# Reordered waits and loads around two stage boundaries of an encoder block: band biases, the plan of left-over blocks, and the first weight pieces

### What is the reference?

```python
x = rms_norm(h, attn_norm_g) @ w_in          # split in q, k, v and the latents
y_a = windowed_gqa(q, k, v, sink)            # scores + band bias, softmax with a sink logit
y_b = latent_attention(...)                  # 8 dense heads, 128-query blocks
h = h + concat([y_a, y_b]) @ w_out
m = rms_norm(h, ffn_norm_g)
top_logit, top_idx = lax.top_k(m @ router_w + router_b, 4)
# for each expert e, on the rows sent to it:
g = xb @ w_gate[e] + b_gate[e]
u = xb @ w_up[e] + b_up[e]
y = clamped_swiglu(g, u) @ w_down[e] + b_down[e]   # times the row's gate, added to h
```

### What was edited?

Four things are moved. In `attend`, VectorE's wait for the band biases and the sink goes from the start of the stage to the first banded unit. In `experts`, the plan is cut in three parts, which VectorE does behind turns 26, 27 and 28, with TensorE's matmuls for it ahead of turns 27 and 28; its constants and the masks are loaded after the sigmoids of turn 0. The two loads of gate and up biases go from ScalarE's queue to SyncE's, ahead of the weights. SyncE holds the third weight piece, and with it all later ones, until the rows of the first turn have been gathered.

```diff
+PLAN_AT = TURNS - 6
...
-                dve.wait_ge(const_in, 32)
                 take_meta(0)
...
                             w0, w1 = window(t)
+                            if n == MLA_HEADS:
+                                dve.wait_ge(const_in, 32)
...
             @block.sync
+                for i, name in enumerate(("b_gate", "b_up")):
+                    sp.dma_start(biasT[:, :, i * FC:(i + 1) * FC], io[name].rearrange("p (e f) -> p e f", f=FC))\
+                        .then_inc(bias_in, 16)
                 for at in range(TURNS):
...
+                        if q == 2:
+                            sp.wait_ge(x_in, 16)
+                            sp.wait_ge(xb_in, 16)
                         load(at, c, e)
...
             @block.scalar
-                for i, name in enumerate(("b_gate", "b_up")):
-                    act.dma_start(biasT[:, :, i * FC:(i + 1) * FC], io[name].rearrange("p (e f) -> p e f", f=FC))\
-                        .then_inc(bias_in, 16)
-                act.dma_start(masks[:], io["masks"]).then_inc(masks_in, 16)
-                for dst, src in ((widths[:], ...), (block_no[:], ...), (row_no[:], ...), (tri[:], ...)):
-                    act.dma_start(dst, src).then_inc(plan_in, 16)
...
                     sigmoids(at, WIDTHS[at])
+                    if at == 0:
+                        act.dma_start(masks[:], io["masks"]).then_inc(masks_in, 16)
+                        for dst, src in ((widths[:], ...), (block_no[:], ...), (row_no[:], ...), (tri[:], ...)):
+                            act.dma_start(dst, src).then_inc(plan_in, 16)
                     results(at, at, at % 2)
...
             @block.vector
-                plan_left()
                 x_copies(0, 0)
...
                     if at + 1 < TURNS:
                         x_copies(at + 1, at + 1)
+                    if at == PLAN_AT:
+                        plan_blocks()
+                    elif at == PLAN_AT + 1:
+                        plan_past()
+                    elif at == PLAN_AT + 2:
+                        plan_rows()
...
             @block.tensor
-                pe.wait_ge(plan_in, 64)
-                pe.wait_ge(blocks_ready, 1)
-                # two matmuls, wait for past_ready, two matmuls
                 transpose_x(0, 0)
                 pe.wait_ge(hidden_zero, 1)
-                pe.wait_ge(left_ready, 1)
                 for at in range(TURNS):
+                    if at == PLAN_AT + 1:
+                        pe.wait_ge(blocks_ready, 1)
+                        # the first two of the same matmuls
+                    if at == PLAN_AT + 2:
+                        pe.wait_ge(past_ready, 1)
+                        # the other two
                     gate_up(at, at, WIDTHS[at], 0)
```

More of the change, by code:

```diff
@@ L1485, in _ @@
             def _(act):
-                for i, name in enumerate(("b_gate", "b_up")):
-                    act.dma_start(biasT[:, :, i * FC:(i + 1) * FC], io[name].rearrange("p (e f) -> p e f", f=FC))\
-                        .then_inc(bias_in, 16)
-                act.dma_start(masks[:], io["masks"]).then_inc(masks_in, 16)
-                for dst, src in ((widths[:], io["widths"][0:E, :]), (block_no[:], io["block_no"]),
-                                 (row_no[:], io["row_no"]), (tri[:], io["tri"][0:E, 0:E])):
-                    act.dma_start(dst, src).then_inc(plan_in, 16)
                 def sigmoids(b, width):
@@ L1512, in _ @@
                     sigmoids(at, WIDTHS[at])
+                    if at == 0:
+                        act.dma_start(masks[:], io["masks"]).then_inc(masks_in, 16)
+                        for dst, src in ((widths[:], io["widths"][0:E, :]), (block_no[:], io["block_no"]),
+                                         (row_no[:], io["row_no"]), (tri[:], io["tri"][0:E, 0:E])):
+                            act.dma_start(dst, src).then_inc(plan_in, 16)
                     results(at, at, at % 2)
@@ L1578, in x_copies, with plan_blocks @@
                                         spread(keep["g_ffn"][:], n), ALU.mult).then_inc(xb_out, 1)
-                def plan_left():
+                def plan_blocks():
                     dve.wait_ge(plan_in, 64)
@@ L1586, in plan_left, with plan_past @@
                     v.tensor_reduce(blocks[:], row_no[:], AX.X, ALU.add).then_inc(blocks_ready, 1)
+                def plan_past():
                     dve.wait_ge(blocks_summed, 1)
@@ L1594, in plan_left, with plan_rows @@
                     v.tensor_tensor(inside[:], inside[:], past[:], ALU.subtract).then_inc(past_ready, 1)
+                def plan_rows():
                     dve.wait_ge(past_summed, 1)
@@ L1706, in down @@
                         last.then_inc(yb_done, 1)
-                pe.wait_ge(plan_in, 64)
-                pe.wait_ge(blocks_ready, 1)
[L1710 to L1715, removed]
                 transpose_x(0, 0)
                 pe.wait_ge(hidden_zero, 1)
-                pe.wait_ge(left_ready, 1)
                 for at in range(TURNS):
+                    if at == PLAN_AT + 1:
+                        pe.wait_ge(blocks_ready, 1)
+                        nc.tensor.matmul(yb_bank[0:E, 0:1], tri[:], blocks[:], start=True, stop=True)
+                        nc.tensor.matmul(yb_bank[:, 1:2], ones[:], blocks[:], start=True, stop=True).then_inc(blocks_summed, 1)
+                    if at == PLAN_AT + 2:
+                        pe.wait_ge(past_ready, 1)
+                        nc.tensor.matmul(yb_bank[:, 64:64 + LEFT], ones[:], past[:], start=True, stop=True)
+                        nc.tensor.matmul(yb_bank[:, 128:128 + LEFT], offset[:].to_broadcast([E, P]), inside[:],
+                                         start=True, stop=True).then_inc(past_summed, 1)
                     gate_up(at, at, WIDTHS[at], 0)
```

### What does the profiler show before the change?

One profiled execution on the slowest core, in us unless ns is written; L12 is line 12 of the kernel. 1 busy time (PEld: TensorE's weight loads), 2 busy tenths in 40 slices (PEclk: granted clock), 3 DMA queues, 4 the chain that ended last, 5 costly groups with the idle time before them and its releaser, 6 DMA issues.

```text
span 2403.9 us, 36883 instructions
## 1 busy us (share of the span) xinstructions
PE 2267.3 (94%) x15236; PEld 1702.6 (71%) x15236; DVE 779.9 (32%) x2243; ACT 459.1 (19%) x1148; POOL 216.2 (9%) x248
## 2 busy tenths in 40 slices
PE   6999799999999639999999999999999999999997
PEld 3554466666666437788877887788788787887875
DVE  3555344454444412222222222222222222222221
ACT  2333334453444300000001000100000000100000
POOL 0000000000000110111111111111010000100000
PEclk9999799999999859999999999999999999999999
DMA  4000500000000196778887988799989989899881
GB/s 153 27 2 1 160 10 28 18 10 28 27 27 28 38 345 226 251 250 291 282 308 250 308 312 317 264 312 321 339 309 339 343 311 339 307 336 346 307 304 19
DMA packets 212010, 492.26 MB, mean 205 GB/s; under 512 B 24608, under 2 KB 28480, under 8 KB 211664
## 3 DMA queue, kind: packets, MB, share of 16 engines
q1 hardware_dynamic: 183888, 449.53, 51.2%
q0 software_dynamic: 16080, 38.27, 7.0%
q10 hardware_dynamic: 11872, 2.06, 0.5%
HBM read 464.59 MB, written 29.82 MB: 206 GB/s over the span
## 4 chain that ended last, share of the span: by engine, by line
PE 63%; ACTq 1%; DMA 1%; DVE 0%; issue 0%; POOL 0%; ACT 0%; POOLq 0%; DVEq 0%
PE gu_bank L1676 40%; PE ya_bank L1690 18%; PE yb_bank L1703 3%; PE xa_bank L1646 1%; ACTq L1489 1%; DMA tri_e<-in_tri 1%; PE xb_bank L1654 0%; ACTq L1487 0%; ACTq L1492 0%; POOL out_y L1425 0%; ACT y_rows L1503 0%; DVE y_rows L1561 0%; PE yb_bank L1713 0%; DVE xT L1577 0%; PE yb_bank L1711 0%
## 5 line engine op out<-in xcount | busy, mean ns | idle before, releaser
L1676 PEld LDWEIGHTS gu_bank<-xT,ring 128*128 128x128 f32 x8192 | 964.6, 191 | 15.7 <-issue 15.7
L1676 PE MATMUL gu_bank<-xT,ring 128*128 128x128 f32 (+10 forms) x8192 | 968.1, 281 | 1.0 <-DVE xT L1577 1.0
L1690 PE MATMUL ya_bank<-ring,hidden 128*128 128x512 f32 x1024 | 446.2, 594 | 0.0
L1690 PEld LDWEIGHTS ya_bank<-ring,hidden 128*128 128x128 f32 x1024 | 192.0, 190 | 230.0 <-issue 225.5
L1538 DVE TENSOR_SCALAR g_in<-gu_bank,bias_cur 128x128 f32<-128x128 f32 (+10 forms) x256 | 92.0, 359 | 683.7 <-PE gu_bank L1676 683.7
L1497 ACT ACTIVATE sig<-g_in 128x128 f32<-128x128 f32 (+10 forms) x256 | 81.0, 317 | 879.2 <-DVE g_in L1538 879.2
L1561 DVE TENSOR_TENSOR y_rows<-ya_bank,b_row 128x512 f32<-128x512 f32 x64 | 41.2, 686 | 383.1 <-PE ya_bank L1690 383.1
L484 PE MATMUL proj_bank<-w_in_sb,normT 128*128 128x512 f32 (+3 forms) x432 | 149.0, 499 | 13.5 <-DVE w_in_sb L369 12.7
L1425 POOL DMA_INDIRECT out_y<-y_rows,tab x32 | 51.9, 1620 | 960.9 <-ACT y_rows L1503 960.9
L1037 PE MATMUL score_bank<-mla_kT,mla_qT 96*128 96x512 f32 x256 | 137.2, 663 | 0.0
L1503 ACT ACTIVATE y_rows<-y_rows,tab 128x512 f32<-128x512 f32 x64 | 42.7, 714 | 478.2 <-DVE y_rows L1561 478.2
(11 more groups left out here) (243 smaller groups left out, 1732.4 us busy)
## 6 DMA issues: line engine op xcount, KB each, us to landing
ring<-in_w_gate SPq DMA_DIRECT2D x64, 2048.0 KB, 12.9
ring<-in_w_up SPq DMA_DIRECT2D x64, 2048.0 KB, 10.9
ring<-in_w_down SPq DMA_DIRECT2D x64, 2048.0 KB, 14.0
b_row<-in_b_down SPq DMA_DIRECT2D x32, 512.0 KB, 9.9
w_in_sb<-in_w_in SPq DMA_DIRECT2D x8, 592.0 KB, 9.0
xt<-in_x SPq DMA_DIRECT2D x8, 512.0 KB, 4.0
resid<-in_x SPq DMA_DIRECT2D x8, 512.0 KB, 4.3
out_y<-resid SPq DMA_DIRECT2D x8, 512.0 KB, 2.6
```

What stands on the lines that cost most here:

```text
L1676: last = nc.tensor.matmul(gu_bank[:, f % 2, i * 256:i * 256 + width], w[:, k, c * P:(c + 1) * P], xT[:, k, 0:width], start=(k == 0), stop= ...
L1690: last = nc.tensor.matmul(ya_bank[:, h, :], hidden[:, k, 0:P], w[:, k % 4, h * 512:(h + 1) * 512], start=(k == 0), stop=(k == FC - 1))
```

### What were the times without the change?

| | us |
|---|---|
| median of 3 runs | 2399.41 |
| lowest to highest | 2391.92 to 2402.0 |
| profiled execution, its own time | 2405.51 |
| its span | 2403.9 |
| PE busy | 2267.3 (94%) |
| DVE busy | 779.9 (32%) |
| last operation of `attend` on VectorE starts | 835.70 |
| plan's constants have landed (the last of the four loads, `tri_e`) | 877.55 |
| first gate/up matmul of the first turn starts | 885.76 |

### What was predicted before the run?

The prediction took TensorE to bound the kernel nearly everywhere and summed 2399.4 - 8 (attention's start) - 18.5 (experts' start) + 2 (plan's matmuls in later turns) = 2375 us, 8 in 10 between 2365 and 2386.

### Faster or slower?

The kernel now needs 1.3% less time.

| | before | after |
|---|---|---|
| median, us (4 runs each) | 2399.57 | 2366.19 |
| lowest to highest | 2391.92 to 2402.0 | 2364.12 to 2367.83 |
| span of the profiled execution | 2403.9 | 2362.4 |

The ratio is 0.9868, with a 95% interval of 0.9851 to 0.9885: 33.4 us less at the medians.

The account below looks back on a forecast made before the run.

Parts of the forecast that it names:

- TensorE bounds nearly everything, so only its idle stretches at the two starts count.: Whole kernel: TensorE bounds it nearly everywhere, so what counts is where it stands still at the start of attention and experts.
- The band wait is worth 8 us.: Start of attention: without VectorE's 15.68 us wait, first maxima and exponentials fall under the second unit's matmuls; about 8 us saved.
- The first gate/up matmul comes 18.5 us earlier, when the rows are there.: Start of experts: rows lie there at about 864.4 us, so that matmul comes at 867 us instead of 885.76.
- The first two pieces queue behind both bias loads and are there about 26 us behind the owners' table, just ahead of need.: Start of experts: both bias loads and 4 MB of weights at 350 GB/s end at about 862 us, just ahead of need.
- Weight pieces three and four, held until the rows are there, come in time for the second half of the first turn's gate/up matmuls.: First experts turn: asked for at 864 us, needed some 19 us into the turn, they should be there by 877.
- The plan costs some 2 us in late turns.: Late experts turns: the plan's matmuls come back between turns, some 2 us of TensorE; VectorE's part hides in its idle time.
- The sum, 2375 us.: Whole kernel: 2399.4 - 8 - 18.5 + 2 = 2375 us, 8 in 10 between 2365 and 2386.
- The fear that the tiny packets hold the first pieces and the gather for 20 us more: Start of experts: with that delay and held pieces missing their half turn by another 10 us, time is about 2405 us.

### Why the kernel became faster, and where the prediction was right and where it was off

**The main cause** is that TensorE no longer stands still at the start of the experts for small loads caught among large ones: 24.0 of the 33.4 us. From the last work of attention (VectorE's write of the owners' table, which says which expert has which turn) to the first gate/up matmul, called the boundary here, it took 50.1 us before and 26.1 us after. The 128 KB load of the up biases, in some 4,100 packets, took 36.2 us to land with some 10 MB of weights passing beside it, and 6.8 us ahead of them; the plan's constants, issued behind a load of masks whose issue held ScalarE's queue for 20.4 us, landed last of all. With the plan and its loads moved late alone the boundary still took 40.1 us, with TensorE waiting 9.5 us for the biases; with the bias loads moved ahead of the weights as well, 28.5 us; with the weights past the first two pieces held back too, 26.1 us. That is 10.0, 11.6 and 2.4 us in this order. The last two stand in for each other: with the plan late and the weights held, but the bias loads beside the first two pieces, the boundary took 27.9 us. The plan's place itself is worth next to nothing: put back in front of the first turn in the changed kernel, with its constants loaded at once on a free queue, it gave a boundary of 26.6 us and 2367.3 us in all, against 2366.2.

The Trainium skill says in "DMA: Bandwidth & Descriptors", section "Queues, rings and completion order", that a DMA engine takes the queues that have work for it in turn, a packet from each. By that rule a load cut into many small pieces is slowed for as long as weights are in the other queue. The runs agree as far as they go: with 4 MB beside it the second bias load landed in 17.7 us, with the unheld weights in 36.2, with none ahead of it in 6.8. The turns themselves are seen in no trace here, and no run changed the size of the packets.

**The second cause** is the wait for the band biases, 10.2 us. VectorE no longer waits at the start of attention for a load that only later units read. Moving this wait alone took the kernel from 2398.4 to 2389.5 us, and the first matmul for the second tile came 22.1 us behind attention's first matmul instead of 32.3.

Together with the plan's small matmuls, which cost 1.1 us in the turns, the sum is 10.2 + 24.0 - 1.1 = 33.1 us, and 33.4 us were measured at the medians.

The steps of the prediction:

- *TensorE bounds nearly everything, so only its idle stretches at the two starts count.* Right: from the first gate/up matmul on, the two kernels differ by 1.1 us in 1503.
- *The band wait is worth 8 us.* The mechanism was right and the term was too small: 10.2 us. The idle stretch gave 7.6 us. The other 2.6 us were nearly all the clock: before, the granted clock was 0.51, the 1.2 GHz level, in the 5 us behind the long idle stretch, and four score matmuls took 3.62 us; after, it was 1.00 and they took 1.88. The prediction had read the idle time and not what the matmuls behind it cost. The Trainium skill tells in "TensorE: Matmul & The Clock Gate", section "Part 1: The HAM clock gate (the "warmup" mystery)", of these two levels, the lower one after idle time; this trace agrees, 3.62 to 1.88 us being nearly a factor of two.
- *The first gate/up matmul comes 18.5 us earlier, when the rows are there.* The releaser was named rightly, and the term was mis-sized: 24.0 us. The step that failed is taking the issue time of the gather and its 7.6 us from the old trace, where all the traffic that the change holds back was still under way. The gather was issued 2.0 us sooner behind the owners' table (19.1 instead of 21.1 us): GpSimd stood 3.8 us instead of 6.4 between the last scatter into the slot table and the table's load, and then 0.6 us longer for that load. It landed in 4.5 us. Without the hold it took 7.4 us, near what was read. The prediction also named the plan as all that stood between the rows and the matmul. VectorE's wait for the biases, which ended at 873.0 us before, would have been next: with the plan late alone only 10.0 us were gained. That the whole term came is owed to the bias loads ahead of the weights, which the prediction had not counted as a gain.
- *The first two pieces queue behind both bias loads and are there about 26 us behind the owners' table, just ahead of need.* The order was right, the size was not: the second piece landed at 824.28 + 13.6 = 837.9 us, 20.6 us behind it, because the two bias loads, with no weights beside them, took 4.6 and 6.8 us, largely at the same time, where 7.1 us had been laid out for each in turn. The pieces never bound.
- *Weight pieces three and four, held until the rows are there, come in time for the second half of the first turn's gate/up matmuls.* Right: asked for at 841.14 us, and turn 0 ran its 256 gate/up matmuls in 40.6 us without a stop, the 40.9 of the kernel before.
- *The plan costs some 2 us in late turns.* It cost 1.1 us, nearly all of it the two pairs of small matmuls, 0.5 and 0.6 us, which do not wait for anything there.
- *The sum, 2375 us.* All three terms erred toward too small a gain, by 2.2, 5.5 and 0.9 us, so 2366.2 lies at the low end of the range of 2365 to 2386, 1.2 us inside it. The fear that the tiny packets hold the first pieces and the gather for 20 us more did not come true: the bias loads were through 7.9 us behind the owners' table.

The two profiled executions differ by 41.5 us, and 7.9 of them are not the change: four of five like tiles of attention ran at a lowered clock before and two after. With the plan put back early the slow tiles were back too, 350.8 us for five as in the kernel before, with the boundary's gain kept.

### What carries over to other kernels?

At the start of a stage, look at what small loads the first matmul waits for and at how many large loads are under way beside them: loads needed first go out first, and prefetches that are not needed for tens of us can wait until those have landed. When such traffic is taken away, the durations of the other small DMAs in that stretch fall as well, as the gather's did here, so the gain can be larger than their old times say. When one wait is taken away, look for the next one behind it. An idle stretch of TensorE can cost more than its length: read the clock and the duration of the matmuls behind it.

### What did the runs show of the hardware that was not expected?

- A 128 KB load of some 4,100 packets, each under 512 B, lands in 4.6 us in an idle stretch and a second one behind it in 6.8 us; the second took 17.7 us beside 4 MB of weights and 36.2 us beside the full stream. The gather of 128 rows of 4 KB took 4.5 us, and 7.4 us with weights under way. Small packets keep the engines busy for little: in the changed kernel the DMA share was 0.87 at 50 GB/s from 820 to 823 us, with the bias loads and the scatters into the slot table under way, and 1.05 at 388 GB/s from 829 to 832 us, with weights.
- TensorE's granted clock dips inside attention although a tile is 97% busy: the same tile took 67.7, 69.1, 69.4, 70.7 or 72.6 us in these traces. The pattern differs between executions, five tiles taking from 342.9 to 350.8 us. Two profiled executions of a kernel like this one can differ by 8 us for it, a quarter of the gain studied here, so a difference of two traces should be cut by stage before it is put down to a change. A dip is a fall to the lower of the two levels for a few us: in the first of the five tiles before, the granted clock was 0.50 from 428.29 to 431.79 us, with TensorE busy throughout. In the 3.5 us before the fall TensorE was busy for 2.92 us, from 421.29 to 424.79, and just as much at the same place of a tile that did not dip, from 478.47 to 481.97 us in the kernel after. What sets off a dip stays open.
